# Sample tile of a hybrid encoder step: z, gates and dense stage as pairs of 64-column matmuls on the two halves of the partitions

## The chip, the cores and the metric

One Trainium2 chip, all 8 cores, each with its own rows of the prompt and one of the 8 sample sequences. The metric is the device time in microseconds (us) of the slowest core. Engines are named as in the profile: PE (TensorE, with PEld for its weight loads), DVE (VectorE), ACT (ScalarE), POOL (GpSimd), SP (the queue that issues most DMAs).

## The reference

One layer of a trunk with width 1024. Each row is normalised and projected by one matrix to 5376 columns: q, k, v of a window attention (mixer A), q, k, v of a band attention (mixer B), a z per mixer (512 each) and two merge gates (1024 each). Then, for the prompt (2 x 16384 rows) and for the sample (8 x 64 rows, with cached keys and values):

```
branch_a = (oa * silu(za)) @ w_o_win
branch_b = (ob * silu(zb)) @ w_o_band
h = h + (sigmoid(ga) * branch_a + sigmoid(gb) * branch_b) @ w_out
gate = sigmoid(rms_norm(h, g_ple) @ w_ple_gate)
return h + gate * (p @ w_ple)
```

## The kernel before

Each core has 4 halo tiles, 32 prompt tiles (main tiles 0 to 31) of 128 rows and, last, one sample tile that holds 64 rows in a tile of 128; its other 64 rows are zero padding. A tile passes three stages. `stage_P` (line 620) projects: q, k, v (part "q"), z ("z") and the gates ("g", "h"), each in pieces of 512 columns by `inproj_ct` (line 571): 8 matmuls that accumulate over the 1024 inputs in one PSUM bank (tile `psmm`, 5 banks). The stationary operand is the transposed activation (128 x 128), the moving operand the weight (128 x 512). `stage_A` (line 741) is the attention: per block of keys a score group (`pss`), an exponential on ACT into `ET`, for the nearest blocks a table multiply on DVE, then the product with v (`pso`); `finish` (line 769) normalises on DVE and multiplies into `zs` on POOL. `stage_Z` (line 846) is the dense stage: transposes of `zs` into `actT`, W_ow and W_ob with a gate each (DVE), the sum in `mbuf`, transposes, W_out, the residual add into `xb`, a cast, transposes, W_pg, a tanh on ACT, W_pl, two DVE steps and the store. The 1024 output columns go in two halves of 512, each its own bank and its own ACT and DVE instructions on all 128 partitions. Main tiles are transposed by DMA, the sample tile by PE (`transposes8`, line 853).

For the sample tile this makes 48 matmuls of 128x512 for z and gates, 4 + 4 per half for W_ow and W_ob, 8 per half for W_out and W_pg and 2 per half for W_pl: 100 in all.

The program order is written out at the end of `build` (lines 1088 to 1097): P of the sample tile, the cache loads (`stage_C`), A of the sample tile, Z of main tile 31, four copies of the caches from DRAM to DRAM (`cache_copies`, line 956, behind the last write of tile 31's `xb`), the sample tile's gates and its Z. A planner (`reschedule`, line 213) then reorders each engine's instructions by estimated costs; from main tile 29 on (`tail_from`, line 1076) what has the longest path behind it goes first. Each engine runs its list in order. A PSUM bank that an instruction reads counts as written by it, so that two readers of one bank run one after the other.

Of the kernel before, what the change touches and what calls it, by code (L numbers as in the profile page):

```python
# [373 lines left out]
def build(NT, stage=9):  # L374
    nc = bass.Bass("TRN2", target_bir_lowering=False, dynamic_dma_scratch_size=4096)
    S = Sched()
    TPC = NT * 128
    RA_, RB_ = 3, 6
    NXB = 3
# [3 lines left out]
    def din(name, shape):  # L383
        return nc.dram_tensor(name, list(shape), F32, kind="ExternalInput").ap()
# [65 lines left out]
    t1 = t1t[:]  # L450
# [5 lines left out]
    def v3(ap2, inner):  # L456
        return ap2.rearrange("p (a b) -> p a b", b=inner)
# [113 lines left out]
    def inproj_ct(t, col0, ncols):  # L571
# [48 lines left out]
    def stage_P(t, parts="xqzgh"):  # L620
# [88 lines left out]
        if "q" in parts:  # L709
            if not full:  # L710
                p_v()
                p_k()
                if needa:
                    p_a()
                p_tr(True, False)
            else:
                bank, br = inproj_ct(t, 0, 512)
                qknorm(t, bank, br, 0, 8, qkn[:, 0:512], "qkn_qa", 0, permute=True)
                p_a()
                bank, br = inproj_ct(t, 1280, 512)  # L720
# [20 lines left out]
    def stage_A(t):  # L741
# [12 lines left out]
        for mixer in ("A", "B"):  # L754
            kts = [vt - 1, vt] if mixer == "A" else [vt - 4, vt - 3, vt - 2, vt - 1, vt]
            units = []

            def pv(hh, n_):
                E, eres, sl = units[n_]
                calls = []  # L760
                for hq in range(4):
                    rhs = va[:, sl, hh, 0:65] if mixer == "A" else vb[:, sl, 2 * hq + hh, 0:65]
                    calls.append(("matmul", (obank[0:NQ, hq * 65:(hq + 1) * 65],
                                             E[:, hh * HQ + hq * NQ:hh * HQ + (hq + 1) * NQ], rhs),
                                  dict(start=(n_ == 0 and hq == 0), stop=(n_ == len(kts) - 1 and hq == 3),
                                       skip_group_check=True)))
                S.group("pe", calls, r=[eres, (f"va{sl}" if mixer == "A" else f"vb{sl}")], w=[ores])

            def finish(hh):
                o3 = obank[0:NQ, 0:260].rearrange("p (h e) -> p h e", e=65)  # L770
                q0 = 4 * (onc[0] % 2)
                on, onres = ont[onc[0] % 2][0:NQ, :], f"on{onc[0] % 2}"
                onc[0] += 1
                rdr = f"st_rd{q0}"
                rd = stq[0:NQ, q0:q0 + 4]
                if mixer == "A":
                    S.ins("dve", "tensor_tensor", out=rd, in0=o3[:, :, 64], in1=esink[0:NQ, 4 * hh:4 * hh + 4],
                          op=ALU.add, r=[ores, "esink"], w=[rdr])
# [15 lines left out]
            for n_, kt in enumerate(kts):
# [51 lines left out]
    def stage_Z(t, part=2):  # L846
# [286 lines left out]
def _make_in_maps(inp, NT):  # L1133
# [79 lines left out]
```

How the kernel before makes its waits and increments, by code:

```python
    def emit_stream(self, eng, e):  # L331
        seen = {}
        for o in self.streams[eng]:
            waits = {}
            for d in o.deps:
                if d.dma is None and d.eng == eng:
                    if eng == "pe" or not SAME_ENGINE_SYNC:
                        continue
                k = id(d.sem)
                if seen.get(k, -1) >= d.val:
                    continue
                if k not in waits or waits[k][1] < d.val:
                    waits[k] = (d.sem, d.val)
            wl = list(waits.values())
            for sem, val in wl:
                seen[id(sem)] = val
            hook = None
            if ATTACH_WAIT and wl and o.dma is None:
                s0, v0 = wl.pop()
                hook = (lambda inst, s0=s0, v0=v0: inst._wait_ge(s0, v0))
            for sem, val in wl:
                e.wait_ge(sem, val)
            res = o.fn(e, hook)
            if o.dma is not None:
                lst = res if isinstance(res, (list, tuple)) else [res]
                assert len(lst) == o.dma[1], (len(lst), o.dma)
                for i_ in lst:
                    i_.then_inc(o.sem, 16)
            elif o.signal:
                last = res[-1] if isinstance(res, (list, tuple)) else res
                last.then_inc(o.sem, 1)
# [761 lines left out]
        @block.sync  # L1123
        def _(e):
            S.emit_stream("sp", e)
            for k, tot in S.dma_tot.items():
                e.wait_ge(dsems[k], tot)
```

## Time and profile before

| | us |
|---|---|
| runs shown | 1210.99, 1305.68 (the median), 1320.73 |
| profiled execution, its own time | 1209.5 |
| span of its slowest core (core 4), from the first to the last instruction | 1207.9 |
| spans of the other cores | 1203.1 to 1207.2 |
| PE busy, core 4 | 1156.1 (96%) |
| DVE, ACT, POOL busy | 723.9, 650.8, 471.8 |

Times in the rows are us from the start of core 4's span. A matmul's row has the partitions and columns of its weights (128\*128: 128 rows, 128 columns), then what it streams (128x512: 512 columns). Matmuls overlap in the pipeline, so that n matmuls of one row begin one slot apart, and the last one's own duration stands at the end. PEclk is the share of TensorE's clock that was granted.

### The profile page before, as it was taken

What the parts mean: (1) busy time and instruction counts of PE and PEld (TensorE: products, weight loads), DVE (VectorE), ACT (ScalarE), POOL (GpSimd) and SP (SyncE); (2) the same over time, 40 slices, a digit from 0 to 9 for tenths busy, and PEclk for the clock granted to TensorE, in tenths of its full rate; (3) what the DMA queues carried; (4) which work ended last, traced back from release to release, by engine and by line L of the source; (5) the groups of instructions that cost most, each with busy time, mean ns of one, the idle gap of its engine ahead of it and who ended that gap; (6) DMA issues with size and microseconds to landing.
All of it is one profiled execution on the core that took longest, in us unless ns stands there. A gap on an engine that the chain in (4) does not pass through costs nothing.

```text
span 1207.9 us, 22110 instructions; the slowest of 8 cores (1203.1 to 1207.9 us)
## 1 busy us (share of the span) xinstructions
PE 1156.1 (96%) x8119; PEld 569.9 (47%) x8275; DVE 723.9 (60%) x1671; ACT 650.8 (54%) x997; POOL 471.8 (39%) x516
## 2 busy tenths in 40 slices
PE   5799999999999999999999999999999999999896
PEld 2455554444444444444444444444444444444442
DVE  2765756556566655566566555565656556766654
ACT  2676554555555455555555555555555555655452
POOL 3743223433344433443444333443444334544520
PEclk9899999999999999999999999999999999999998
DMA  9999412333343334333443333333433344444463
GB/s 177 211 179 173 87 47 72 58 75 59 74 86 81 76 81 82 75 70 64 81 87 78 78 82 78 78 66 66 83 85 76 77 86 92 100 70 90 86 80 90
DMA packets 170252, 106.84 MB, mean 88 GB/s; under 512 B 149024, under 2 KB 154272, under 8 KB 167680
## 3 DMA queue, kind: packets, MB, share of 16 engines
q1 hardware_dynamic: 152608, 71.30, 25.6%
q0 software_dynamic: 17536, 34.12, 17.8%
q8 instruction: 66, 1.08, 0.4%
q14 instruction: 42, 0.34, 0.1%
HBM read 80.56 MB, written 21.50 MB: 84 GB/s over the span
## 4 chain that ended last, share of the span: by engine, by line
PE 91%; DMA 2%; DVE 2%; issue 2%; POOL 1%; ACT 1%; DVEq 0%; ACTq 0%; SPq 0%; POOLq 0%
PE psmm L203 81%; PE pss L203 6%; PE pso L203 5%; DMA xb<-xe 2%; POOL st L190 1%; DVE st L190 0%; DVE qkn L190 0%; DVE xb L190 0%; DVE psmm L190 0%; DVE scr L190 0%; DVE stq L190 0%; DVE ET L190 0%; DMA actT<-mbuf 0%; ACT ET L190 0%; ACT t1t L190 0%
## 5 line engine op out<-in xcount | busy, mean ns | idle before, releaser
L203 PE MATMUL psmm<-W_in,xT 128*128 128x512 bf16 (+1 forms) x2726 | 633.1, 370 | 11.8 <-issue 7.6
L203 PEld LDWEIGHTS psmm<-W_in,xT 128*128 128x128 bf16 x2848 | 251.7, 98 | 251.7 <-issue 12.0
L190 POOL TENSOR_TENSOR st<-st,mhalf 128x8 f32<-128x8 f32 (+1 forms) x174 | 227.6, 1313 | 164.5 <-DVE st L190 161.1
L190 ACT ACTIVATE ET<-pss 128x1024 bf16<-128x1024 f32 (+1 forms) x220 | 221.5, 1007 | 124.2 <-PE pss L203 122.1
L190 ACT ACTIVATE tg<-psmm,st 128x512 bf16<-128x512 f32 x132 | 90.1, 687 | 168.1 <-PE psmm L203 168.1
L190 POOL TENSOR_TENSOR zs<-ont,zs 128x256 bf16<-128x256 f32 (+1 forms) x132 | 89.5, 678 | 216.3 <-DVE ont L190 216.2
L203 PE MATMUL psmm<-W_pg,actT 128*128 128x512 bf16 x515 | 122.2, 386 | 4.9 <-DVE qkn L190 3.0
L203 PE MATMUL psmm<-W_out,actT 128*128 128x512 bf16 x521 | 120.3, 379 | 1.8 <-ACT actT L190 0.7
L190 ACT ACTIVATE scr<-psmm 128x512 f32<-128x512 f32 (+1 forms) x137 | 70.4, 517 | 66.3 <-PE psmm L203 44.9
L190 DVE TENSOR_TENSOR ET<-ET,tabAs 128x1024 bf16<-128x1024 bf16 (+1 forms) x66 | 44.8, 679 | 97.4 <-ACT ET L190 96.5
L190 DVE SCALAR_TENSOR_TENSOR psmm<-t1t,psmm 128x512 f32<-128x512 f32 x66 | 43.0, 693 | 94.5 <-PE psmm L203 94.5
L190 DVE SCALAR_TENSOR_TENSOR xb<-psmm,xb 128x512 f32<-128x512 f32 x132 | 90.7, 687 | 12.2 <-PE psmm L203 11.0
L190 DVE TENSOR_TENSOR qkn<-psmm,st 128x512 bf16<-128x512 f32 (+1 forms) x137 | 80.4, 588 | 18.9 <-POOL st L190 15.9
L190 ACT ACTIVATE t1t<-psmm,stq 128x512 f32<-128x512 f32 x66 | 45.3, 687 | 84.4 <-PE psmm L203 82.3
L190 DVE TENSOR_REDUCE st<-scr 128x8 f32<-128x512 f32 (+1 forms) x137 | 77.4, 579 | 22.0 <-ACT scr L190 21.4
L203 PEld LDWEIGHTS psmm<-W_pg,actT 128*128 128x128 bf16 x528 | 51.9, 99 | 68.1 <-issue 4.2
L190 DVE TENSOR_TENSOR ET<-ET,tabBs 128x1024 bf16<-128x1024 bf16 (+1 forms) x66 | 46.0, 697 | 59.6 <-ACT ET L190 59.6
L203 PEld LDWEIGHTS psmm<-W_out,actT 128*128 128x128 bf16 x528 | 50.4, 98 | 61.3 <-DVE qkn L190 1.2
L203 PEld LDWEIGHTS pso<-vb,ET 128*128 128x128 bf16 (+1 forms) x1320 | 61.1, 98 | 37.3 <-issue 1.9
L190 DVE SCALAR_TENSOR_TENSOR t1t<-tg,psmm 128x512 f32<-128x512 bf16 x66 | 45.0, 686 | 38.6 <-PE psmm L203 38.5
L203 PE MATMUL pso<-vb,ET 128*128 128x65 bf16 (+1 forms) x1320 | 66.6, 194 | 0.5 <-DVE ont L190 0.5
L203 PE MATMUL pss<-qbT,kbT 64*128 64x128 bf16 (+1 forms) x1320 | 65.0, 218 | 1.0 <-ACT ET L190 1.0
(104 smaller groups left out, 1237.4 us busy)
## 6 DMA issues: line engine op xcount, KB each, us to landing
y<-xb SPq DMA_DIRECT2D x32, 512.0 KB, 2.6
xb<-xm SPq DMA_DIRECT2D x29, 512.0 KB, 3.9
W_in<-w_in POOLq DMA_DIRECT2D x10, 1024.0 KB, 27.0
xT<-xmT POOLq DMA_DIRECT2D x28, 256.0 KB, 3.9
xb<-xe POOLq DMA_DIRECT2D x2, 1536.0 KB, 13.6
pT<-pmT POOLq DMA_DIRECT2D x32, 64.0 KB, 2.4
W_out<-w_out POOLq DMA_DIRECT2D x2, 1024.0 KB, 63.0
W_pg<-w_pg POOLq DMA_DIRECT2D x2, 1024.0 KB, 59.2
```

Of the source, the lines that this page charges most:

```text
L190: inst = getattr(e, method)(*[_res(a_) for a_ in args], **{k_: _res(a_) for k_, a_ in kw.items()})
L203: last = getattr(e, m)(*[_res(a_) for a_ in a], **{k_: _res(a_) for k_, a_ in k.items()})
```

## The change

For the sample tile alone, z, gates and dense stage use a stationary operand of 64 columns (its 64 real rows). Two matmuls write the two halves of the partitions of one bank: for z, mixer A's 512 columns on partitions 0 to 63 and mixer B's on 64 to 127; for a gate, and for each product of the dense stage, output columns 0 to 511 on the lower and 512 to 1023 on the upper half. The number of matmuls stays 100; ACT and DVE then work on one 128x512 tile where they had two. Mixer B's attention writes partitions 64 to 127, and its `zs` multiply runs on DVE. The residual needs x in that split form: a second load (`xsp`, 256 KB, SP queue) overwrites half of `xb` once x has been squared for the norm. The sum of squares of the two halves is joined by a matmul of float32 with a 0/1 matrix (`pairm`). In `stage_Zs` the copy of a transposed tile is split between ACT and DVE, and the store is two DMAs. The host lays out `xs` with its rows twice and adds `xsp`.

```diff
+    def split_mm(bank, pairs, kc, r, bres, mark=()):
+        calls = []
+        for k_ in range(kc):
+            for i_, (lhs, rhs) in enumerate(pairs):
+                calls.append(("matmul", (bank[64 * i_:64 * i_ + 64, :], lhs(k_), rhs(k_)),
+                              dict(start=(k_ == 0), stop=(k_ == kc - 1), skip_group_check=True)))
...
+    def split_proj(t, cols):
...
+        split_mm(bank, [(lambda k_: xa[:, k_ * 128:k_ * 128 + 64], lambda k_, ri=ri: W_in[ri][:, k_, :]) for ri in ris],
+                 8, [xares] + [f"W_in_r{ri}" for ri in ris], bres)
...
+        if kind == "sample":
+            if "x" in parts:
+                S.ins("sp", "dma_start", out=X[:, 0:512], in_=xsp, w=[xres], dma=("ld_xsp", 1))
+            if "z" in parts:
+                bank, br = split_proj(t, (768, 2816))
...
+            if "g" in parts:
+                for gi in range(2):
+                    bank, br = split_proj(t, (3328 + gi * 1024, 3840 + gi * 1024))
...
+            P0 = 64 if (kind == "sample" and mixer == "B") else 0
...
-                S.ins("pool", "tensor_tensor", out=z_ap, in0=v3(on, 64), in1=z_ap, op=ALU.mult,
+                S.ins("dve" if P0 else "pool", "tensor_tensor", out=z_ap, in0=v3(on, 64), in1=z_ap, op=ALU.mult,
...
+    def stage_Zs(t):
...
+            S.ins("act", "copy", actT[:, o_:o_ + 256], trz[:, 0:256], r=[tres], w=[dres[0] + "0"], est=0.4)
+            S.ins("dve", "tensor_copy", out=actT[:, o_ + 256:o_ + 512], in_=trz[:, 256:512], r=[tres], w=[dres[0] + "1"],
...
+        bank, bres = sdense(W_ow, "W_ow", lambda k_: actT[:, k_ * 128:k_ * 128 + 64], ra, 4)
+        gate(0, bank, bres, t1[:, 0:512], ["t1_0"])
...
+        S.ins("dve", "scalar_tensor_tensor", out=X, in0=bank, scalar=0.25, in1=X, op0=ALU.mult, op1=ALU.add,
...
+        S.ins("pe", "matmul", sb_[:, 0:1], pairm, stq[:, 8:9], start=True, stop=True, r=["t1_1", "st_h"], w=[sbr], est=0.3)
...
+        for hf in range(2):
+            S.ins("sp", "dma_start", out=ys[:, hf * 512:(hf + 1) * 512], in_=X[hf * 64:(hf + 1) * 64, :], r=[xres],
+                  dma=("st_" + xres, 1))
```

The end of PE's list before, from the last W_pg matmuls of main tile 31 (128x512 x8) on; all `W_in,xT` rows here are the sample tile's z and gates:

```order
L203 MATMUL psmm<-W_pg,actT 128x512 x8
L203 MATMUL psmm<-W_in,xT 128x512 x2
L203 MATMUL psmm<-identb,zs 128x128 x4
L203 MATMUL psmm<-W_pl,pT 128x512 x2
L203 MATMUL psmm<-W_in,xT 128x512 x6
L203 MATMUL psmm<-W_ow,actT 128x512 x4
L203 MATMUL psmm<-W_ob,actT 128x512 x4
L203 MATMUL psmm<-W_in,xT 128x512 x8
L203 MATMUL psmm<-W_pl,pT 128x512 x2
L203 MATMUL psmm<-W_ow,actT 128x512 x4
L203 MATMUL psmm<-W_ob,actT 128x512 x4
L203 MATMUL psmm<-identb,mbuf 128x128 x4
```

Here 16 matmuls of the gates and 4 of tile 31's W_pl stand between the steps of the sample tile's dense stage. The same place in the change, from tile 31's W_pg to the end of PE's list:

```order
L203 MATMUL psmm<-W_pg,actT 128x512 x12
L203 MATMUL psmm<-identb,zs 128x128 x4
L203 MATMUL psmm<-W_pl,pT 128x512 x4
L203 MATMUL psmm<-W_ow,actT 64x512 x8
L203 MATMUL psmm<-W_ob,actT 64x512 x8
L203 MATMUL psmm<-identb,mbuf 128x128 x4
L203 MATMUL psmm<-W_out,actT 64x512 x16
L203 MATMUL psmm<-identb,mbuf 128x128 x4
L190 MATMUL psmm<-stq,t1t 128x1
L203 MATMUL psmm<-W_pg,actT 64x512 x16
```

All z and gate matmuls and the sample tile's W_pl now stand ahead of tile 31's W_pg, and nothing but tile 31's W_pl stands between the steps of the dense stage. On DVE the end of the list in the change, from the second gate of the sample tile on, reads:

```order
L190 SCALAR_TENSOR_TENSOR psmm<-tg,psmm 128x512
L190 TENSOR_TENSOR t1t<-identb 128x64
L190 TENSOR_TENSOR mbuf<-psmm,t1t 128x512
L190 SCALAR_TENSOR_TENSOR xb<-psmm,xb 128x512
L190 COPY actT<-psmm 128x256
L190 SCALAR_TENSOR_TENSOR xb<-psmm,xb 128x512
L190 COPY actT<-psmm 128x256
L190 TENSOR_SCALAR stq<-psmm 128x1
L190 SCALAR_TENSOR_TENSOR psmm<-t1t,psmm 128x512
L190 SCALAR_TENSOR_TENSOR xb<-psmm,xb 128x512
```

One instruction stands where the list before had two of each kind; the first `xb` row is still tile 31's, and one of the two steps that build `pairm` (`t1t<-identb`) stands between gate and sum.

## Rows read from the trace of the kernel before

**Rows 1.** The page: busy time by engine, and the chain that ended last.
```profile
span 1207.9 us, 22110 instructions; the slowest of 8 cores (1203.1 to 1207.9 us)
...
PE 1156.1 (96%) x8119; PEld 569.9 (47%) x8275; DVE 723.9 (60%) x1671; ACT 650.8 (54%) x997; POOL 471.8 (39%) x516
...
PE 91%; DMA 2%; DVE 2%; issue 2%; POOL 1%; ACT 1%; DVEq 0%; ACTq 0%; SPq 0%; POOLq 0%
```
**Rows 2.** Stretches at the end: length, busy PE PEld DVE ACT POOL, PEclk, DMA.
```profile
1157.45:1177.76 20.31, 20.00 (x180) 9.81 (x184) 9.76 (x26) 11.44 (x20) 3.42 (x6) 1.00 0.46 73
1177.76:1187.14 9.38, 8.60 (x46) 4.06 (x45) 6.41 (x10) 3.31 (x6) 0.33 (x1) 1.00 0.00 0
1187.14:1194.71 7.57, 4.64 (x28) 2.16 (x28) 3.51 (x7) 2.14 (x4) 0.13 (x1) 1.00 0.84 242
1194.71:1203.10 8.39, 5.93 (x19) 2.26 (x20) 2.58 (x4) 1.38 (x2) 0.41 (x1) 0.80 0.19 72
```
**Rows 3.** The same view, around the fall of the granted clock.
```profile
1186.30:1191.50 5.20, 3.95 (x22) 1.71 (x20) 2.58 (x5) 0.59 (x1) 0.00 (x0) 1.00 0.81 176
1191.50:1194.70 3.20, 0.81 (x9) 0.45 (x8) 1.75 (x5) 2.14 (x4) 0.12 (x1) 1.00 0.67 287
1194.70:1198.10 3.40, 3.17 (x8) 1.19 (x9) 0.00 (x0) 0.00 (x0) 0.42 (x1) 0.50 0.45 175
```
**Rows 4.** Timeline of PE: start, length, engine, line, operation, count.
```profile
1167.86 0.61 PE L203 MATMUL psmm<-W_in,xT 128*128 128x512 bf16 x2
1168.39 0.57 PE L203 MATMUL pso<-vb,ET 128*64 128x65 bf16 x12
...
1176.29 1.90 PE L203 MATMUL psmm<-W_pg,actT 128*128 128x512 bf16 x8
...
1194.71 2.74 PE L203 MATMUL psmm<-W_pg,actT 128*128 128x512 bf16 x6 [1.09 <-ACT actT L190]
```
**Rows 5.** Matmuls and weight loads by shape, 1153 to 1208: busy us, mean ns.
```profile
L203 PE MATMUL psmm<-W_in,xT 128*128 128x512 bf16 x53 | 13.9, 380 | 0.3 <-issue 0.2
...
L203 PE MATMUL pss<-qaT,kaT 64*128 64x256 bf16 x4 | 0.6, 279 | 0.0
...
L203 PEld LDWEIGHTS psmm<-W_in,xT 128*128 128x128 bf16 x56 | 4.8, 98 | 4.6
...
L203 PEld LDWEIGHTS pso<-vb,ET 128*64 128x64 bf16 x40 | 1.6, 110 | 1.7 <-issue 1.7
```
**Rows 6.** DVE and ACT by shape, 1153 to 1208: busy us, mean ns.
```profile
L190 DVE SCALAR_TENSOR_TENSOR xb<-psmm,xb 128x512 f32<-128x512 f32 x9 | 6.2, 688 | 1.7 <-PE psmm L203 1.6
...
L190 DVE COPY actT<-psmm 128x512 bf16<-128x512 bf16 x3 | 1.3, 425 | 3.6 <-PE psmm L203 3.6
...
L190 ACT ACTIVATE t1t<-psmm,stq 128x512 f32<-128x512 f32 x4 | 2.8, 688 | 6.6 <-PE psmm L203 6.6
...
L190 ACT COPY actT<-psmm 128x512 bf16<-128x512 bf16 x3 | 1.7, 579 | 2.3 <-PE psmm L203 2.3
...
L190 ACT CAST mbuf<-xb 128x512 bf16<-128x512 f32 x2 | 1.2, 619 | 5.4 <-DVE xb L190 5.4
...
L190 ACT ACTIVATE kaT<-psmm,cons_s 128x128 bf16<-128x128 bf16 x1 | 0.4, 368 | 1.3 <-PE psmm L190 1.3
```
**Rows 7.** Timeline: the squaring of the sample's x, and SP's queue.
```profile
1129.75 1.05 ACT L190 ACTIVATE scr<-xb 128x1024 bf16<-128x1024 f32 x1
...
1126.47 0.33 SPq L190 DMA_DIRECT2D vband<-scr  x1
1133.79 2.54 SPq L190 DMA_TRANSPOSE actT<-mbuf  x2
...
1190.06 0.59 SPq L190 DMA_DIRECT2D vws<-cvw  x1
1203.16 0.50 SPq L190 DMA_DIRECT2D ys<-xb  x1
```
**Rows 8.** DMA issues, 1183 to 1208: KB, us from issue to landing.
```profile
vws<-cvw SPq DMA_DIRECT2D x1, 32.0 KB, 9.5
```

More of the change, by code:

```diff
@@ L387, in dout @@
         return nc.dram_tensor(name, list(shape), F32, kind="ExternalOutput").ap()
-    xe = [din(f"xe{i}", [128, 3 * D]) for i in range(2)]; xm = din("xm", [TPC, D]); xs = din("xs", [128, D])
+    xe = [din(f"xe{i}", [128, 3 * D]) for i in range(2)]; xm = din("xm", [TPC, D]); xs = din("xs", [128, D]); xsp = din("xsp", [128, 512])
     xmT = din("xmT", [TPC, D]); xsT = din("xsT", [128, D])
@@ L581, in inproj_ct @@
         return bank, bres_
+    def split_mm(bank, pairs, kc, r, bres, mark=()):
[4 more added lines that the diff above has]
+                              dict(start=(k_ == 0), stop=(k_ == kc - 1), skip_group_check=True)))
+            if k_ % 4 == 3 or k_ == kc - 1:
+                S.group("pe", calls, r=r, w=[bres] + list(mark), est=0.22 * len(calls) / 2)
+                calls = []
+    def split_proj(t, cols):
+        bank, bres = next_mm()
+        xa, xares = xT_of(t)
+        ris = [WPIECES.index((c_, c_ + 512)) for c_ in cols]
+        split_mm(bank, [(lambda k_: xa[:, k_ * 128:k_ * 128 + 64], lambda k_, ri=ri: W_in[ri][:, k_, :]) for ri in ris],
+                 8, [xares] + [f"W_in_r{ri}" for ri in ris], bres)
+        return bank, bres
     def next_scr():
@@ L724, in stage_P @@
                 p_tr(True, True)
+        if kind == "sample":
[3 more added lines that the diff above has]
+                bank, br = split_proj(t, (768, 2816))
+                tz, tzres = next_scr()
+                S.ins("act", "activation", out=tz, in_=bank, func=AF.Tanh, scale=rxh, r=[br, rxr], w=[tzres], est=0.69)
+                S.ins("dve", "scalar_tensor_tensor", out=zs[par][:, 0:512], in0=tz, scalar=1.0, in1=bank,
+                      op0=ALU.add, op1=ALU.mult, r=[tzres, br], w=[f"zs{par}{m_}{i_}" for m_ in "AB" for i_ in range(2)])
+            if "g" in parts:
+                for gi in range(2):
+                    bank, br = split_proj(t, (3328 + gi * 1024, 3840 + gi * 1024))
+                    S.ins("act", "activation", out=tg[par][:, gi * 512:(gi + 1) * 512], in_=bank, func=AF.Tanh,
+                          scale=rxh, r=[br, rxr], w=[f"tg{par}_{gi}"], est=0.69)
+            return
         if "z" in parts and full:
@@ L756, in stage_A @@
             units = []
+            P0 = 64 if (kind == "sample" and mixer == "B") else 0
+            PS = slice(P0, P0 + NQ)
             def pv(hh, n_):
@@ L762, in pv @@
                     rhs = va[:, sl, hh, 0:65] if mixer == "A" else vb[:, sl, 2 * hq + hh, 0:65]
-                    calls.append(("matmul", (obank[0:NQ, hq * 65:(hq + 1) * 65],
+                    calls.append(("matmul", (obank[P0:P0 + NQ, hq * 65:(hq + 1) * 65],
                                              E[:, hh * HQ + hq * NQ:hh * HQ + (hq + 1) * NQ], rhs),
@@ L769, in finish @@
             def finish(hh):
-                o3 = obank[0:NQ, 0:260].rearrange("p (h e) -> p h e", e=65)
+                o3 = obank[PS, 0:260].rearrange("p (h e) -> p h e", e=65)
                 q0 = 4 * (onc[0] % 2)
-                on, onres = ont[onc[0] % 2][0:NQ, :], f"on{onc[0] % 2}"
+                on, onres = ont[onc[0] % 2][PS, :], f"on{onc[0] % 2}"
                 onc[0] += 1
                 rdr = f"st_rd{q0}"
-                rd = stq[0:NQ, q0:q0 + 4]
+                rd = stq[PS, q0:q0 + 4]
                 if mixer == "A":
-                    S.ins("dve", "tensor_tensor", out=rd, in0=o3[:, :, 64], in1=esink[0:NQ, 4 * hh:4 * hh + 4],
+                    S.ins("dve", "tensor_tensor", out=rd, in0=o3[:, :, 64], in1=esink[PS, 4 * hh:4 * hh + 4],
                           op=ALU.add, r=[ores, "esink"], w=[rdr])
@@ L781, in finish @@
                     S.ins("dve", "reciprocal", out=rd, in_=o3[:, :, 64], r=[ores], w=[rdr])
-                S.ins("dve", "tensor_scalar", out=rd, in0=rd, scalar1=rx[0:NQ, :], scalar2=None, op0=ALU.mult,
+                S.ins("dve", "tensor_scalar", out=rd, in0=rd, scalar1=rx[PS, :], scalar2=None, op0=ALU.mult,
                       r=[rdr, rxr], w=[rdr])
@@ L787, in finish @@
                     yc = hh * 256
-                    z_ap = v3(zs[par][0:NQ, yc:yc + 256], 64)
+                    z_ap = v3(zs[par][PS, yc:yc + 256], 64)
                 else:
-                    z_ap = zs[par][0:NQ, 512:1024].rearrange("p (hq two d) -> p two hq d", two=2, d=64)[:, hh]
-                S.ins("pool", "tensor_tensor", out=z_ap, in0=v3(on, 64), in1=z_ap, op=ALU.mult,
+                    z_ap = zs[par][PS, (0 if P0 else 512):(512 if P0 else 1024)].rearrange("p (hq two d) -> p two hq d", two=2, d=64)[:, hh]
+                S.ins("dve" if P0 else "pool", "tensor_tensor", out=z_ap, in0=v3(on, 64), in1=z_ap, op=ALU.mult,
                       r=[onres, f"zs{par}{mixer}{hh}"], w=[f"zs{par}{mixer}{hh}"], est=0.67)
@@ L996, in Z @@
         S.cur = ("Z", t["li"])
-        stage_Z(t, part)
+        if t["kind"] == "sample":
+            stage_Zs(t)
+        else:
+            stage_Z(t, part)
     m = mains
@@ L1175, in _make_in_maps @@
                 hm[:, i] = NEG
-        xs_ = np.zeros((128, D), np.float32); xs_[:64] = xsm[k]
+        xs_ = np.concatenate([xsm[k], xsm[k]], axis=0)
+        xsp_ = np.concatenate([xsm[k][:, 0:512], xsm[k][:, 512:1024]], axis=0)
         ps_ = np.zeros((128, PLE), np.float32); ps_[:64] = psm[k]
```

55 lines of the change are left out of this document (54 added, 1 removed).

## The prediction

> **What bounds the kernel now.** I read the page first: PE is busy 96% of the span and carries 91% of the chain that ended last [rows 1]. The change touches only the sample tile, whose work stands at the very end, so the question is what bounds the last 55 us of 1207.9. The view of stretches answers it [rows 2]. Up to 1187 PE is full (20.00 of 20.31, then 8.60 of 9.38): there an instruction of PE costs its whole length and other engines cost nothing. From 1187.14 to the end PE is busy 4.64 of 7.57 and 5.93 of 8.39: there nothing but the sample tile is left and each step waits for the one before, so ACT and DVE count as much as PE.
>
> The timeline of PE gives the price of a matmul [rows 4]: eight take 1.90, one 0.38 [rows 5], so a slot is (1.90 - 0.38) / 7 = 0.217, and from the end of the last slot to the next engine's start I count 0.2 (0.38 - 0.217 and some hundredths of hand-over). At the lower clock six take 2.74, the last about 0.63: (2.74 - 0.63) / 5 = 0.42 per slot. When that came is in [rows 3]: with PE busy 3.95 of 5.20 the granted clock was full (2.4 GHz), after 3.20 with 0.81 busy it stood at 0.50 (1.2 GHz) for the 3.40 in which W_pg began. Seven slots at 0.42 in place of 0.217 cost about 1.5 here.
>
> **Two matmuls in one slot?** No row shows two matmuls on the two column halves. The nearest are the score matmuls on the two row halves: four of 279 ns are busy 0.6 together [rows 5], two pairs of 0.28, so the two of a pair run at once. The products with v (128\*64) use one column half only and follow each other at (0.57 - 0.2) / 11 = 0.034, the 27 ns of 65 columns and a little [rows 4]. The price of a pair thus lies between 0.217 (as with row halves) and 0.434 (one after the other); I take 0.217. The Trainium skill speaks for the lower end (TensorE: Matmul & The Clock Gate, "Measured speedup vs the span model"): three column tiles of 32 gained 2.38 of 3. By that ratio a pair would take about 0.27, and the sum below would come out some 2.5 higher; no run here shows it.
>
> **The change, part by part.** Time zero is the end of tile 31's last W_pg slot, 1176.29 + 8 x 0.217 = 1178.03 [rows 4].
>
> *Ahead of it.* 48 z and gate matmuls were split: 8 ahead of the first score, 24 from there to zero, 16 behind zero. In the change all 48 lie between first score and zero as 24 slots, with W_pl as 2 more. So this stretch holds as much PE work as before plus 0.4, and begins earlier by the four slots (0.9) that left its front. New are waits that the gate matmuls covered: behind the last score, product waits for exponential and table multiply, with only W_pl beside, about 0.9 (exponential 0.6, multiply 0.4 and hand-overs, less the W_pl slots). The three come to +0.4; I count 0, with -1 to +1.5 as ends. Fewer tanh and DVE steps cost nothing back here, since PE covers them. Mixer B's multiply goes to DVE: 0.4 to 0.7, beside twelve W_pg slots (2.6).
>
> *Zero to W_out: before 9.11* (1187.14 - 1178.03). After: transposes 0.22, two W_pl slots 0.43, 0.2, a DVE step of 0.69 [rows 6] that stands ahead of the copy, half a copy (0.28; a whole one is 0.425) and hand-over: W_ow at 1.9. Eight pairs for W_ow and W_ob 1.74, 0.2, gate 0.69, one `pairm` step 0.2, sum 0.69, hand-over: 5.45. Transposes 0.42, then the ACT half copy (0.45, between 0.37 for 128 columns and 0.58 for 512) and the DVE half 0.28, one after the other as they read one bank: W_out at 6.7. Saves 2.4.
>
> *W_out to W_pg: before 7.57* [rows 2]. After: pairs 1.74, 0.2, residual 0.69, cast 0.62, transposes 0.42, ACT half copy 0.45 behind a squaring that is half as wide (+0.3), DVE half 0.28, hand-overs 0.2: 4.9. Saves 2.7. The small float32 matmul has no row; 0.2 to 1 us, hidden beside the copies up to some 0.5, then DVE and POOL behind it lie beside W_pg. I take 0.
>
> *W_pg to the last DVE step: before 8.39* [rows 2], of which 1.5 is clock. After: pairs 1.74, 0.2, tanh 0.69, two DVE steps 1.38, hand-overs 0.1: 4.1. Saves 4.3, W_pl being long done.
>
> *Clock.* In the change PE does 0.22 of transposes in the 3.0 us between W_ob and W_out, and 0.22 and the small matmul in the 3.2 between W_out and W_pg. Both are like the stretch after which the clock fell [rows 3]; before, only one was. Free of it the 1.5 is in the saving above; I charge 1.5 for each of W_out and W_pg, 3.0, with 0 and 3.4 (16 slots at 0.42) as ends.
>
> *Store and loads.* Two stores of half the size are issued one behind the other: +0.5 [rows 7], 0 to 0.6. The copies of the caches land at 1190.06 + 9.5 = 1199.6 even if they start no earlier [rows 7, 8]; the last store, issued near 1197.3, needs the 4.7 that it needs now (1203.16 to 1207.9), so they end nothing, until the other savings reach some 9. The new load of x waits on SP for the squaring, which ends near 1130.9 with its read-out; it takes 0.33 as its like did and SP's next work is at 1133.79 [rows 7]: hidden with 2.6 to spare.
>
> Sum: 0 - 2.4 - 2.7 - 4.3 + 3.0 + 0.5 = -5.9. The profiled execution took 1209.5, near the lowest of the runs shown (1210.99) and 96 under their median of 1305.68; the forecast is for an execution like it: 1209.5 - 5.9 = 1203.6.
>
> **Rivals.**
> - *Pairs run one after the other.* Place: every pair. Ahead of zero 26 slots more, 5.6, of which 0.9 falls into the new wait: +4.7; behind it 24 more, +5.2. Sum -5.9 + 9.9 = +4.0, 1213.5: slower than before, as the split copies, the clock and the second store are still paid. It decides from the point where the second matmul of a pair adds 5.9 / 9.9 of a slot, 0.13. For it: no row shows column halves side by side. Against it: row halves do.
> - *A weight load in the open.* A load of 64 columns in this mode lasts 110 ns, one of 128 columns 98 [rows 5]. If each pair waited for one, 50 x 0.11 = 5.5, less 0.9 in the new wait: -5.9 + 4.6 = -1.3, 1208.2. Against it: the products with v follow each other at 0.034 with such loads, so these are hidden there. The Trainium skill has the rule that this rests on (TensorEngine Tiling (Array Packing), "Gotcha 2: Feature Incompatibilities"): column tiling switches off Fast Weight Load. The trace agrees in that half the columns take no less time to load.
> - *The clock stays up* through W_out and W_pg: 3.0 comes back, 1200.6. Against it is [rows 3]; for it, that the PE work is in shorter bursts with gaps that I only estimate, and cores may differ in it (their spans run from 1203.1 to 1207.9 [rows 1]).
>
> **How the numbers follow.** The forecast has 0.65 (its own range 1201.5 to 1206), the open load 0.13, one after the other 0.12, the clock that stays up 0.10. From 1199 (clock up and the first stretch 1 shorter) to 1211 (half the serial case left out) holds 8 of 10. Two per cent of the profiled time is 24 us, about what a measurement of this kernel can tell from no change; no case comes near it, since all the work touched lies in the last 55 us and the largest single term is 5.6. So within 2% has 0.97, faster 0.01, slower 0.02.
>
> **What would show it.** Right: in the changed profile eight pairs at about 1.9 us (sixteen starts, two per 0.217); W_out some 6.7 behind tile 31's last W_pg slot; one tanh and two DVE steps behind W_pg; a clock of 0.50 over parts of W_out and W_pg. Wrong: sixteen matmuls of W_out over 3.5 us at full clock; a wait of PE on a bank or on `zs` ahead of tile 31's W_pg longer than 1.5; the transposes at 1133.79 late; a last landing that is a cache copy.

## The result and the profile after

The changed kernel took 1203.74, 1203.88, 1204.28 and 1204.35 us, median 1204.1; the kernel before, run beside it, 1210.12 and 1210.99. The ratio is 0.9946, 95% interval 0.9922 to 0.997: 6.5 us, about half a per cent. (The median of 1305.68 shown for before holds runs in which the cores of one or both dies had a lower granted clock; such runs are left out of every comparison here.) A second series gave 0.9944 (0.9929 to 0.996). The forecast was 1203.6, 1199 to 1211.

The page answers to [rows 1]: the span is 5.1 shorter and PE's busy time 8.0.

```profile
span 1202.8 us, 22087 instructions; the slowest of 8 cores (1197.3 to 1202.8 us)
...
PE 1148.1 (95%) x8113; PEld 567.5 (47%) x8265; DVE 719.0 (60%) x1667; ACT 647.0 (54%) x993; POOL 469.7 (39%) x514
```

PE's timeline of the slowest core (core 0), to be read beside [rows 4]; in brackets PE's idle time ahead of the row and what ended it:

```profile
1172.31 0.29 PE L203 MATMUL pss<-qbT,kbT 64*128 64x64 bf16 x8
...
1174.10 0.31 PE L203 MATMUL pso<-vb,ET 128*64 128x65 bf16 x4 [0.83 <-DVE ET L190]
...
1178.84 0.39 PE L203 MATMUL psmm<-identb,zs 128*128 128x128 bf16 x4
1179.07 1.03 PE L203 MATMUL psmm<-W_pl,pT 128*128 128x512 bf16 x4
1180.77 1.05 PE L203 MATMUL psmm<-W_ow,actT 128*64 128x512 bf16 x8 [0.68 <-DVE actT L190]
1181.66 1.03 PE L203 MATMUL psmm<-W_ob,actT 128*64 128x512 bf16 x8
1184.28 0.40 PE L203 MATMUL psmm<-identb,mbuf 128*128 128x128 bf16 x4 [1.59 <-DVE mbuf L190]
1185.46 2.92 PE L203 MATMUL psmm<-W_out,actT 128*64 128x512 bf16 x16 [0.79 <-DVE actT L190]
1189.95 0.61 PE L203 MATMUL psmm<-identb,mbuf 128*128 128x128 bf16 x4 [1.56 <-ACT mbuf L190]
1190.57 0.59 PE L190 MATMUL psmm<-stq,t1t 128*128 128x1 f32 x2
1191.40 3.62 PE L203 MATMUL psmm<-W_pg,actT 128*64 128x512 bf16 x16 [0.24 <-DVE actT L190]
```

Eight matmuls on the two halves (W_ow) take 1.05, which is what four of full width take (W_pl, 1.03): a pair costs one slot, (1.05 - 0.40) / 3 = 0.217. The sixteen of W_out and of W_pg last 2.92 and 3.62, though W_out at the full clock is 1.92 (below). The view of stretches, with the columns of [rows 2], has the reason in its PEclk column:

```profile
1178.84:1185.46 6.62, 3.56 (x29) 1.56 (x27) 5.34 (x11) 1.32 (x3) 0.00 (x0) 1.00 0.00 0
1185.46:1188.40 2.94, 2.92 (x16) 1.02 (x16) 0.00 (x0) 0.00 (x0) 0.00 (x0) 0.63 1.37 312
1188.40:1191.40 3.00, 1.20 (x6) 0.85 (x7) 1.04 (x3) 1.61 (x4) 0.00 (x0) 0.50 0.72 306
1191.40:1195.10 3.70, 3.62 (x16) 1.26 (x16) 0.01 (x1) 0.00 (x0) 0.54 (x1) 0.50 0.40 159
```

The clock is granted at 0.63 over W_out and at 0.50 (1.2 GHz) over all of W_pg. The cores differ in this: on seven of the eight W_out or W_pg lasts longer than at the full clock, but core 4, with the same gaps ahead of them (1.59, 0.79 and 1.56), kept it through both:

```profile
1181.99 1.92 PE L203 MATMUL psmm<-W_out,actT 128*64 128x512 bf16 x16 [0.79 <-DVE actT L190]
...
1186.71 1.92 PE L203 MATMUL psmm<-W_pg,actT 128*64 128x512 bf16 x16 [0.23 <-DVE stq L190]
```

DVE's timeline of core 0 has the last two steps and SP's the store:

```profile
1195.90 0.69 DVE L190 SCALAR_TENSOR_TENSOR psmm<-t1t,psmm 128x512 f32<-128x512 f32 x1 [4.49 <-ACT t1t L190]
1196.63 0.69 DVE L190 SCALAR_TENSOR_TENSOR xb<-psmm,xb 128x512 f32<-128x512 f32 x1
```
```profile
1197.40 1.14 SPq L190 DMA_DIRECT2D ys<-xb  x2
```

In the prediction's own stretches (zero is the end of tile 31's last W_pg slot: 1178.03 before, 1178.84 after, where the transposes of `zs` follow at once):

| stretch | before | forecast | after | change |
|---|---|---|---|---|
| W_pg of tile 30 to zero | 38.70 | 38.7 | 37.63 | -1.07 |
| zero to W_out | 9.11 | 6.7 | 6.62 | -2.49 |
| W_out to W_pg | 7.57 | 4.9 + 1.5 clock | 5.94 | -1.63 |
| W_pg to the last DVE step's end | 8.39 | 4.1 + 1.5 clock | 5.92 | -2.47 |
| that end to the end of the span | 4.80 | 5.3 | 5.48 | +0.68 |
| sum | 68.57 | 62.7 | 61.59 | -6.98 |

The span fell by 5.1 and not by 7.0 because core 0 was late before any of this began: tile 30's W_pg starts at 1141.21, on core 4 of the kernel before at 1139.33.

```profile
1141.21 5.31 PE L203 MATMUL psmm<-W_pg,actT 128*128 128x512 bf16 x16 [2.99 <-DVE qkn L190]
```
```profile
1139.33 5.31 PE L203 MATMUL psmm<-W_pg,actT 128*128 128x512 bf16 x16 [2.99 <-DVE qkn L190]
```

Those 1.88 arose in the head, which the change does not touch. No run separates what of them is mere spread between cores (in before that row starts between 1136.78 and 1139.33). The rows show one cause, the stretch from 59.80 on core 0 after (first fence) and on core 4 before (second):

```profile
59.80:63.20 3.40, 3.15 (x11) 1.54 (x13) 1.85 (x5) 1.58 (x5) 2.63 (x3) 0.50 0.96 161
```
```profile
59.80:63.20 3.40, 3.35 (x20) 1.63 (x19) 2.58 (x6) 2.83 (x9) 2.50 (x4) 1.00 1.02 176
```

Core 0 did 11 matmuls there at half the clock where the other did 20. No core of the profiled run of before had this stretch; of after one had, and it became the slowest. Two cores have a low clock there in each of e7 and e12 too, which keep the old sample tile, so the change does not bring it. The mean span of the eight cores, which depends less on such a core, fell by 7.0 (1205.8 to 1198.8), near the sum.

### The profile page after: what moved, and what is told of

The parts are those of the page before. It is cut to its first block, busy times and chain, and to the rows that moved or that the text cites. A ratio compares the mean times of both kernels' runs of the same rounds, so it can differ in the third digit from the quotient of the medians.

```text
span 1202.8 us, 22087 instructions; the slowest of 8 cores (1197.3 to 1202.8 us)
## 1 busy us (share of the span) xinstructions
PE 1148.1 (95%) x8113; PEld 567.5 (47%) x8265; DVE 719.0 (60%) x1667; ACT 647.0 (54%) x993; POOL 469.7 (39%) x514
## 4 chain that ended last, share of the span: by engine, by line
PE 91%; DMA 3%; DVE 3%; issue 2%; POOL 1%; ACT 1%; DVEq 0%; ACTq 0%; SPq 0%; POOLq 0%
PE psmm L203 80%; PE pss L203 6%; PE pso L203 5%; DMA xb<-xe 1%; POOL st L190 1%; DMA identb<-ident 1%; DVE qkn L190 0%; DVE st L190 0%; DMA qkn<-ckb 0%; DVE psmm L190 0%; DVE xb L190 0%; DVE ET L190 0%; DVE stq L190 0%; ACT ET L190 0%; DMA actT<-mbuf 0%
## 5 line engine op out<-in xcount | busy, mean ns | idle before, releaser
L203 PE MATMUL psmm<-W_in,xT 128*128 128x512 bf16 (+2 forms) x2729 | 628.8, 370 | 11.7 <-issue 7.7
L203 PEld LDWEIGHTS psmm<-W_in,xT 128*128 128x128 bf16 (+1 forms) x2848 | 251.8, 98 | 249.1 <-issue 13.9
L203 PE MATMUL psmm<-W_pg,actT 128*128 128x512 bf16 (+1 forms) x516 | 120.4, 391 | 4.0 <-DVE qkn L190 3.0
L203 PE MATMUL psmm<-W_out,actT 128*128 128x512 bf16 (+1 forms) x521 | 119.2, 384 | 1.5 <-DVE actT L190 0.8
L203 PEld LDWEIGHTS psmm<-W_pg,actT 128*128 128x128 bf16 (+1 forms) x528 | 51.3, 101 | 65.7 <-DVE qkn L190 3.5
L203 PEld LDWEIGHTS psmm<-W_out,actT 128*128 128x128 bf16 (+1 forms) x528 | 50.1, 99 | 60.5 <-DVE qkn L190 1.2
```

Source lines behind the costliest of these rows:

```text
L203: last = getattr(e, m)(*[_res(a_) for a_ in a], **{k_: _res(a_) for k_, a_ in k.items()})
```

## The experiments

Times are medians of the runs that the comparison uses. "Again" is the changed kernel run beside e1, e2 and e3, as their yardstick. The other runs come from two further series on other chips, beside the kernel before alone, so the ratios compare them better than the times. The intervals of e2, e3, e4, e6, e8 and e10 overlap that of "again": what those edits do is read from the traces.

| run | time | ratio to before (95%) |
|---|---|---|
| again | 1203.8 | 0.9944 (0.9929 to 0.996) |
| halves in runs (e1) | 1210.4 | 0.9993 (0.9983 to 1.0003) |
| fillers (e2) | 1202.7 | 0.9936 (0.9921 to 0.9952) |
| one DVE copy (e3) | 1203.1 | 0.9935 (0.9917 to 0.9953) |
| late gate (e4) | 1205.8 | 0.9952 (0.9936 to 0.9969) |
| fillers, early cache copies (e6) | 1202.6 | 0.9935 (0.9915 to 0.9955) |
| fillers in before (e7) | 1210.5 | 0.9996 (0.9986 to 1.0006) |
| five edits (e8) | 1203.0 | 0.9935 (0.9918 to 0.9952) |
| gate halves in runs of 16 (e9) | 1208.1, one run | none |
| SP's waits ahead (e10) | 1203.4 | 0.9943 (0.9927 to 0.9958) |
| best (e11) | 1197.9 | 0.9897 (0.9881 to 0.9913) |
| SP's waits ahead, in before (e12) | 1210.2 | 1.0 (0.999 to 1.0009) |

**The yardstick.** 

> The changed kernel a second time, as the reference of this series. All theories: 1204 us (1203.5 to 1204.5). If the low clock near the end is a matter of the work on PE, W_out and W_pg are again at 0.50 of the clock on most cores; if it came by chance on that chip, on fewer than three of eight.

Measured 1203.03 to 1205.27. The low clock was there again: on its slowest core W_out and W_pg of sixteen last 2.87 and 3.63, and on seven of eight cores one of them or both last longer than 1.92 (core 1 has 1.92 for both).

**Are the two of a pair at once? (e1, e9)** All matmuls of the lower half first, then all of the upper:

```diff
-        for k_ in range(kc):
-            for i_, (lhs, rhs) in enumerate(pairs):
+        seq = [(k_, i_) for i_ in range(2) for k_ in range(kc)]
+        for n_, (k_, i_) in enumerate(seq):
```

> The same matmuls, banks, engines and lists, but in each group of eight or sixteen all matmuls of the lower half of the partitions go first and then all of the upper half, so that no two neighbours write different halves (but for one place in the middle of a bank). Theory (the two matmuls of a pair run at once, and the saving rests on that): up to 26 slots more ahead of the end of tile 31's W_pg and 24 behind it, 50 x 0.217 = 10.9 less 0.9 that falls into the new wait = +9.9 on 1204.1, and up to 2.7 back if a busier PE keeps its clock: 1211 to 1214; eight matmuls of W_ow last 1.9 in place of 1.05. Rival (the saving comes from the halved steps of ACT and DVE and from the new order alone): 1203.5 to 1205.

Measured 1210.4, +6.6, and as slow as before: without the pairing the gain is gone. My figure was too high, and the detail that I gave for W_ow was wrong. How much the halved steps of ACT and DVE give by themselves e1 does not tell. PE's timeline of e1:

```profile
1171.49 4.29 PE L203 MATMUL psmm<-W_in,xT 128*64 128x512 bf16 x23
...
1184.18 1.06 PE L203 MATMUL psmm<-W_ow,actT 128*64 128x512 bf16 x8 [0.68 <-DVE actT L190]
...
1188.90 4.47 PE L203 MATMUL psmm<-W_out,actT 128*64 128x512 bf16 x16 [0.79 <-DVE actT L190]
```

W_ow, four of the lower half and then four of the upper, still lasts 1.06: four slots. The last 24 of the gates (8, 8 and 8 behind one another: the row of 23 and one before it) take 20 slots and not 12: the 23 start within (4.29 - 0.38) / 0.217 = 18 slots, so they fill 19, and one stands before. In the single records of a bank's 16 one half runs alone for four matmuls, then four of each half start side by side, then the other half runs alone. So the upper half may start while up to four of the lower half are still to come. That explains the figure: of the 50 shared slots e1 loses 28 (8 of z, where the two eights are parted by a score, 12 of the gates, 4 each of W_out and W_pg), and 28 x 0.217 = 6.1. (The 4.47 of W_out is mostly at half the clock, and is not used for this.) e9 puts this to the test with the gates' 16 lower halves ahead of the 16 upper ones:

```diff
-                for gi in range(2):
-                    bank, br = split_proj(t, (3328 + gi * 1024, 3840 + gi * 1024))
+                for i_ in range(2):
+                    for gi in range(2):
...
+                        S.group("pe", [("matmul", (gb[gi][0][64 * i_:64 * i_ + 64, :], xa[:, k_ * 128:k_ * 128 + 64], W_in[ri][:, k_, :]),
```

> The changed kernel, with the four halves of the two gates issued in runs of 8 of one kind of half: 16 matmuls on the lower half of the partitions (two banks), then 16 on the upper. The run with halves issued 4 and 4 cost no slot more than pairs, the one with 8 and 8 cost 4 of 8 (12 slots in place of 8). Theory (the upper half may start up to four matmuls ahead of the lower half's end, each half in its own order): 32 matmuls take 28 slots, 6.1 us, in place of 16 (3.5): the start of the gate matmuls to the last score 2.6 later, and the time 1206.4. Rival (what decides is whether the two halves of one bank lie within 16 matmuls, or both halves run at once however far apart): 24 slots or fewer, 1205.5 or less. Other rival (all in the order of issue, and the overlap before was of the weight load only): 32 slots.

```profile
1168.66 1.67 PE L203 MATMUL psmm<-W_in,xT 128*64 128x512 bf16 x7
...
1170.74 4.29 PE L203 MATMUL psmm<-W_in,xT 128*64 128x512 bf16 x23
```

The first eight stand alone (8 slots), the 24 take 20: 28, as expected, so four and no more overlap. The single run gave 1208.1 against 1206.4 expected, which settles nothing; its stretch from the first gate matmul (1168.42) to the last score (1174.97) is 2.4 longer than in "again" (1167.93 to 1172.06), of 2.6 expected.

**Is it the gaps that cost the clock? (e2)** Matmuls whose result nobody reads fill the three gaps:

```diff
...
+        def filler(n, after):
+            S.group("pe", [("matmul", (ps_s[:, 0:512], ident[:], W_out[:, i_, 0:512]), dict(start=True, stop=True))
+                           for i_ in range(n)], r=[after, "ident", "W_out0"], w=["pss0"], est=0.22 * n)
...
+        filler(6, "m_ob")
...
+        filler(2, "m_tr")
...
+        filler(5, "m_out")
...
```

> The changed kernel with 13 matmuls of 128x512 added into the bank of the scores, which nobody reads: 6 behind W_ob, 2 behind the transposes of mbuf, 5 behind W_out, each in a gap in which PE waited (1.59, 0.79 and 1.56 us), so that PE is idle for no more than some 0.3 us at a stretch between W_ob and W_out and between W_out and the transposes. Theory (the clock falls because PE is mostly idle in these gaps): W_out and W_pg run at the full clock, 2.92 and 3.62 become 1.9 each, 2.7 saved: 1201.4 (1200.5 to 1202.5). Rival 1 (the clock doesn't hang on these gaps): 1204 to 1205. Rival 2 (matmuls of 64 columns at the end lower the clock, busy or not): W_pg still at 3.4 or more, 1203 to 1205.

PE's timeline and the stretch over W_pg:

```profile
1184.74 1.92 PE L203 MATMUL psmm<-W_out,actT 128*64 128x512 bf16 x16 [0.36 <-DVE actT L190]
1186.59 1.25 PE L203 MATMUL pss<-W_out,identb 128*128 128x512 bf16 x5
...
1189.46 1.92 PE L203 MATMUL psmm<-W_pg,actT 128*64 128x512 bf16 x16 [0.24 <-DVE actT L190]
```
```profile
1189.46:1191.40 1.94, 1.92 (x16) 0.82 (x16) 0.01 (x1) 0.00 (x0) 0.54 (x1) 1.00 0.00 0
```

The clock is 1.00 over both, and on every one of the eight cores both sixteens last 1.92; both rivals fall. As core 4 of the changed kernel shows, the gaps do not bring the clock down each time; with the gaps filled it fell on no core. This also gives the stretches free of the clock: 6.62 from zero to W_out, 4.72 (1184.74 to 1189.46) to W_pg, 4.22 to the last DVE end (1193.68), against 6.7, 4.9 and 4.1 in the forecast. The clock thus cost core 0 of the changed kernel 1.22 + 1.70 = 2.9, of 3.0 charged. Yet the time fell by only 1.1, within intervals that overlap, and 1202.7 lies outside the range expected: the span now ends 7.7 behind the last DVE step. The DMA view from 1183 on has the reason:

```profile
ys<-xb SPq DMA_DIRECT2D x2, 128.0 KB, 5.0
kws<-ckw SPq DMA_DIRECT2D x1, 32.0 KB, 11.7
vws<-cvw SPq DMA_DIRECT2D x1, 32.0 KB, 10.7
```

The cache copies still fill the DMA engines when the store comes, which takes 5.0 to land; in the changed kernel it takes 2.3. The copies had been hidden behind the slow clock. That they are the cause e6 tests.

**Cache copies out of the way (e6).**

```diff
-    cache_copies([f"xb{t['li'] % NXB}"])
+    cache_copies(["m_sc"])
```

> The filler matmuls of the run before (13, in the three gaps), and the four cache copies from DRAM to DRAM start behind the last score group of the sample tile (near 1172) in place of behind the last write of tile 31's xb (near 1184). Theory (with the clock up the store is issued at 1193.8 while the cache copies, which land at 1199.3, still hold the DMA engines, so the span ended 7.7 behind the last DVE step in place of 5.5): with the copies out of the way the end is 5.3 behind the last DVE step, the span 1199 and the time 1200.5 (1199.8 to 1201.2). Rival 1 (the stores are slow by themselves at that place): 1202.5 to 1203. Rival 2 (the copies hold up the transposes by DMA of tile 31 and its store): W_pg of tile 31 late by 1 us or more, 1203 or above.

The store lands in 2.4 again, the span ends 5.4 behind the last DVE step (1194.19 to 1199.6), and tile 31 is not late (20.45 from the first score to zero, 20.38 after): the theory's mechanism is shown. The time is not settled, and no better than that of e2: 1201.18 for the profiled run, as expected, but 1202.60 and 1203.36 for the other two.

```profile
ys<-xb SPq DMA_DIRECT2D x2, 128.0 KB, 2.4
```

**The clock in the kernel before (e7).** Seven fillers behind the sample tile's last W_out matmul:

```diff
...
+        if kind == "sample":
+            filler(7, "m_out")
...
```

> The kernel before, with 7 filler matmuls of 128x512 into the bank of the scores behind the last W_out matmul of the sample tile, in a gap of 1.3. Theory (in the kernel before the low clock took 1.5 of W_pg, and it came because PE was mostly idle ahead of it): W_pg at the full clock on nearly all cores, W_pg to the last DVE step 6.9 in place of 8.4, time 1211.0 - 1.5 = 1209.5. Rival (the clock falls all the same, since the gap of 1.1 ahead of W_pg stays): 1211.

```profile
1194.72 1.67 PE L203 MATMUL pss<-W_out,identb 128*128 128x512 bf16 x7
1196.23 0.61 PE L203 MATMUL psmm<-identb,mbuf 128*128 128x128 bf16 x8
1197.91 3.63 PE L203 MATMUL psmm<-W_pg,actT 128*128 128x512 bf16 x16 [1.07 <-ACT actT L190]
1201.37 1.03 PE L203 MATMUL psmm<-W_pl,pT 128*128 128x512 bf16 x4
```

From the first W_pg matmul to W_pl it is 3.46 in place of 5.13 (1194.71 [rows 4] to 1199.84), and W_pg to the last DVE end 6.7 in place of 8.39: 1.7 in the trace. The time fell by 0.5, and the interval runs from -1.7 to +0.7: inconclusive. The profiled run's slowest core began tile 30's W_pg at 1142.64, 3.3 later than core 4 before.

**One copy or two halves? (e3)** One DVE copy of 512 columns in place of 256 on ACT and then 256 on DVE.

```diff
-            S.ins("act", "copy", actT[:, o_:o_ + 256], trz[:, 0:256], r=[tres], w=[dres[0] + "0"], est=0.4)
-            S.ins("dve", "tensor_copy", out=actT[:, o_ + 256:o_ + 512], in_=trz[:, 256:512], ...
+            S.ins("dve", "tensor_copy", out=actT[:, o_:o_ + 512], in_=trz[:, 0:512], ...
```

> The copy of a transposed tile is one DVE instruction of 512 columns in place of 256 on ACT and then 256 on DVE. In the changed kernel's chain the two take 0.38 + 0.30 and a hand-over of 0.03; one of 512 took 0.44 before. Theory (the two halves run one after the other, so the split loses time): 0.3 saved ahead of W_out and 0.3 ahead of W_pg, and ahead of W_ow 0.4 to 0.7, as the planner now puts the copy ahead of a step of main tile 31: -1.0 to -1.3, 1202.8 to 1203.1. Rival (DVE is the busier engine, and the longer copy holds up its other steps): 1204 to 1204.5.

Measured 1203.1, -0.7; the intervals of the two overlap, so the trace must decide. DVE's timeline:

```profile
1180.73 0.42 DVE L190 COPY actT<-psmm 128x512 bf16<-128x512 bf16 x1 [1.48 <-PE psmm L203]
...
1185.39 0.68 DVE L190 SCALAR_TENSOR_TENSOR xb<-psmm,xb 128x512 f32<-128x512 f32 x1
1185.99 0.41 DVE L190 COPY actT<-psmm 128x512 bf16<-128x512 bf16 x1
```

Ahead of W_pg, transposes to first matmul fell from 1.45 to 1.14, the 0.3 expected; and ahead of W_ow 0.75 was won (1.93 to 1.18 from the transposes on). But the two `xb` steps of tile 31, which DVE did earlier or in its idle time before, now stand among the gates, where W_ow to the next transposes grew by 0.40 (3.51 to 3.91), and ahead of the copy for W_out, which won 0.12 and not 0.3. Theory and rival each had a share.

**The wait behind the last score (e4).** The second gate's matmuls may start only behind the last score.

```diff
...
-                    bank, br = split_proj(t, (3328 + gi * 1024, 3840 + gi * 1024))
+                    bank, br = split_proj(t, (3328 + gi * 1024, 3840 + gi * 1024), ["m_sc"] if gi else [])
...
```

> The changed kernel, but the second gate's 16 matmuls may start only behind the last score group, so that they and not an idle PE stand between that score and its product with v; its tanh then stands behind the last exponential on ACT and no longer ahead of it. Theory (the wait of 0.83 of PE for ET behind the last score is new and lies on the path, and 0.69 of it is the tanh that holds up the exponential): the wait shrinks to 0.2 or less, the first score to the transposes of zs lasts 20.4 - 0.7 = 19.7, the time 1203.1. Rival (other waits behind it, for actT by DMA or for the product's DVE steps, take its place): 20.2 to 20.4 and 1203.8.

Measured 1205.8 and 20.94 from the first score to the transposes (1159.16 to 1180.10): no gain. The rival holds in kind (another wait takes the place of the first), but the stretch is longer than its 20.2 to 20.4 too. The view of PE's waits in that stretch:

```profile
PE pso L203 <- DVE ont L190: 1.1, 1, 1.1
```

The wait for `ET` is gone and one of 1.07 for `ont` stands in its place: both halves of the heads use one bank, and the second half's products wait until DVE has read the first. In the change the same wait was covered by four W_pg matmuls, which now stand behind it.

**Everything at once, and what sets the end (e8, e10 to e12).** e8 takes e6 with e3 and e4 and issues the second half of the store on ACT's queue:

```diff
...
-            S.ins("sp", "dma_start", out=ys[:, hf * 512:(hf + 1) * 512], in_=X[hf * 64:(hf + 1) * 64, :], r=[xres],
+            S.ins("act" if hf else "sp", "dma_start", out=ys[:, hf * 512:(hf + 1) * 512], in_=X[hf * 64:(hf + 1) * 64, :], r=[xres],
...
```

> All together in the changed kernel: fillers, cache copies behind the last score, the second gate behind the last score, one copy by DVE per transposed tile, the second half of the store issued by ACT at the same time as the first by SP. Theory: the single gains add up, 1203.8 - 2.9 (clock) - 0.7 (cover) - 0.8 (copies) - 0.5 (store) = 1198.9 (1198 to 1200). Rival (the end is then set by another landing, the store of tile 31's y or a cache copy): 1200 to 1201.5.

Measured 1203.0, above the theory's range and the rival's. First score to the last DVE end is 34.8 (38.9 after), so the tail did gain 4, but the end came 7.2 behind it (1194.23 to 1201.4). The view of one source line, SP's waits for all DMA semaphores at the program's end, in e8 (first), in the changed kernel and in the kernel before:

```profile
L1239 SPq EVENT_SEMAPHORE  x74: 17/17/17, 1197.0 to 1201.1; - x74
```
```profile
L1233 SPq EVENT_SEMAPHORE  x72: 17/17/17, 1198.6 to 1202.5; - x72
```
```profile
L1127 SPq EVENT_SEMAPHORE  x71: 17/17/17, 1203.7 to 1207.6; - x71
```

In the changed kernel 72 waits, one each 0.05 though nearly all were met long ago, begin when SP has issued its last store and run to the end of the span; in before it is 71. In e8 ACT's store is the first of them, so all 74 stand behind its landing. With them moved ahead of the store:

```diff
...
+            late = [k for k in S.dma_tot if k.startswith(("st_", "kv"))]
+            def pre():
+                for k, tot in S.dma_tot.items():
+                    if k not in late:
+                        e.wait_ge(dsems[k], tot)
+            S.emit_stream("sp", e, pre, ("Z", samp["li"]))
+            for k in late:
+                e.wait_ge(dsems[k], S.dma_tot[k])
```

> The changed kernel, in which SP waits for all DMA semaphores but those of stores and caches ahead of the last two stores in place of behind them. In the changed kernel 73 such waits of 0.05 stand behind the last store's issue (1198.24 to 1202.3), while the store itself has landed at 1200.0. Theory (these waits, not the landing, set the end, and so the 0.6 of the second store's issue): the end comes 3.4 behind the last DVE step in place of 5.5, the time 1201.7 (1201 to 1202.3). Rival (the store's landing and a fixed closing set the end): 1203.5 to 1204.3.

Last DVE end to the end of the span: 3.9 (1197.86 to 1201.8), not 5.5; of the 2.1 expected 1.5 came. 16 waits are left and take 2.4, more than 16 x 0.05, so I take it (it is argued) that the store now binds by its landing.

```profile
L1238 SPq EVENT_SEMAPHORE  x56: 17/17/17, 1190.1 to 1193.3; - x56
...
L1241 SPq EVENT_SEMAPHORE  x16: 17/17/17, 1199.1 to 1201.5; - x16
```

The time did not fall clear of the noise (1202.21 to 1203.98, a ratio of 0.9943 against 0.9944): the slowest core had the late head once more, tile 30's W_pg at 1142.24.

> The kernel before with the same move of SP's waits. It has one store of the full width, issued at 1203.16, so the end is then its landing and the few waits left: 2.9 behind the last DVE step in place of 4.8, 1211.0 - 1.9 = 1209.1. Against the changed kernel with the same move this gives what the change is worth with the closing out of the way: theory -7.2 (the change's 6.6 up to the last DVE step, and the second store's 0.6), rival -6.6.

In before the end came 4.0 behind the last DVE step, not 4.8 and not the 2.9 expected; the time is that of before (1.0). With the move in both, the change is worth 6.9 (means 1203.2 against 1210.1), which does not tell 7.2 from 6.6.

> The changed kernel with fillers, cache copies behind the last score, one copy by DVE per transposed tile, the second half of the store on ACT, and SP's waits ahead of the store (the second gate as in the change). Theory: the first score to the last DVE step as in the run with all of these but the waits (34.8), the end 3.2 behind it in place of 7.2: 1203.0 - 4.0 = 1199.0 (1198.3 to 1200). Rival (the slowest core is set by a head that another core's low clock makes late, so that the tail's saving shows only in part): 1200 to 1201.5.

Measured 1197.21, 1197.73, 1198.10 and 1200.81: ratio 0.9897 (0.9881 to 0.9913), wholly below the changed kernel's interval. This version beats both kernels, by 6 and by 12.5 us. The profiled run was the 1200.81, whose core 2 was the slowest by 2.8, with a low clock in the head and again at 1175.9, behind waits of PE of 0.83 and 0.95; from first score to last DVE end it took 36.9. The other seven took 34.4 to 34.9 for that, as expected, and ended at 1192.2 to 1196.5. On all eight the end came some 4 behind the last DVE step, not 3.2. Three runs lie up to 1.1 below the theory's range, the profiled one in the rival's.

```profile
core 2: 1199.3 us, clock 0.992
...
core 7: 1196.5 us, clock 0.994
```

## Why the prediction was right, and where it was not

The step that failed stands under *Ahead of it*: "as much PE work as before plus 0.4", and with it the term that I counted as 0. It measured -1.07, the largest miss of the sum.

*Ahead of zero.* I had 8 of the z and gate matmuls ahead of the first score and 24 from there to zero. PE's list has 4 and 28: of the two rows of four ahead of the first score, the one at 1154.70 belongs to v (columns 2304 to 2816 of the projection), which the change does not split and which stands there after it too, at 1157.50. The rows of before (first fence) and after, up to the first score:

```profile
1154.70 1.03 PE L203 MATMUL psmm<-W_in,xT 128*128 128x512 bf16 x4
...
1156.49 1.03 PE L203 MATMUL psmm<-W_in,xT 128*128 128x512 bf16 x4
1157.45 0.28 PE L203 MATMUL pss<-qaT,kaT 64*128 64x256 bf16 x2
```
```profile
1157.50 1.03 PE L203 MATMUL psmm<-W_in,xT 128*128 128x512 bf16 x4
1158.46 0.28 PE L203 MATMUL pss<-qaT,kaT 64*128 64x256 bf16 x2
```

So 28 slots became 24 and 2 of W_pl, -0.43 and not +0.4. The four slots out of the front came as said (W_pg of tile 30 to the first score: 18.12 before, 17.25 after, -0.87), and so did the new wait (0.83, of 0.9). From the first score to zero PE is busy 19.09 of 20.40, before 20.29 of 20.60: -1.2, or about -1.0, since the idle 0.18 put down to "issue" stands where W_pg shows 3 of its 4 matmuls and is rather a matmul without a record than a wait. Of this the count is 0.43 and the transposes of `zs`, which now stand behind zero, 0.22. The last 0.4 I can only argue: z and gate matmuls have the products' shape (128\*64), so that the changes of shape of about 0.1 in [rows 4] fall away beside them. That part of the cause stays open.

- *Two matmuls in one slot*: right, 0.217 a pair. "One after the other" and "a weight load in the open" are both out: the eight of W_ow last 1.05. The ratio of the Trainium skill (TensorE: Matmul & The Clock Gate, "Measured speedup vs the span model"), for three tiles of 32 columns, does not carry over to two of 64: by it I estimated 0.27 for a pair, and two halves gave 2.0 of 2 here. The loss of Fast Weight Load, which the Trainium skill states for column tiling (TensorEngine Tiling (Array Packing), "Gotcha 2: Feature Incompatibilities"), cost nothing that a row shows.
- *Zero to W_out, W_out to W_pg, W_pg to the last step*: 6.7, 4.9 and 4.1 forecast without the clock, 6.62, 4.72 and 4.22 measured in e2.
- *Clock*: 3.0 charged, 2.9 measured on core 0 (1.22 and 1.70, each forecast as 1.5), and e2 shows that it stays up when the gaps are filled. But I had it fall once for each of W_out and W_pg and come back between, as in [rows 3]; on core 0 it fell in W_out and stayed low through a W_pg in which PE was busy 3.62 of 3.70. The rival of the clock that stays up came true on core 4.
- *Store*: +0.5 forecast, +0.68 measured, for a reason that I did not see. I read the 4.7 from the store's issue to the end as its landing. The end of the span is not the landing but the 72 waits behind the issue (e8, e10), 71 in before; the second issue of 0.6 delays these. The cache copies "end nothing, until the other savings reach some 9" held: with 2.9 more saved than the 7.0 they held up the end (e2, e6).
- *The head* was in no term: by the rows at 59.80 a core may lose some 1.9 there to the clock, and the slowest of eight cores is often one that did. It nearly cancelled the term ahead of zero (+1.88 - 1.07), so that 1203.6 stands so near to 1204.1 by luck; by the parts alone the sum was off by a microsecond (-5.9 against -6.98).
- *What can be told from no change*: I put it at about two per cent. Half a per cent was told from none here: the interval ends at 0.997.

## What to carry to other kernels

A tile with 64 rows can send two matmuls of 512 columns through PE in one slot, if they write different halves of the partitions and stand no more than four apart in PE's list; ACT and DVE then have one step where they had two. Where work shrinks so far that PE idles between dependent steps, the clock can take part of the gain back (2.9 on core 0 here), and a few idle matmuls in the gaps win it again. It shows in the time only when what the end waits for is dealt with too: here 72 waits for transfers long done, and copies that had been hidden. With the fillers, the single copy and the store on two queues, all of it was worth 6 us (e11), about as much as the change itself; no one of these edits alone changed the time clear of the noise.

## What was not expected of the hardware

- The two halves keep their own order: groups of 4 and 4 cost nothing over pairs, 8 and 8 cost 12 slots in place of 8, 16 and 16 cost 28 in place of 16 (e1, e9). The Trainium skill says that tiles operate independently (TensorEngine Tiling (Array Packing), "Key Properties"); the runs agree, up to four matmuls ahead and no further.
- A wait for a semaphore already met costs SP 0.05 us, and 72 of them 3.9.
- The advice of the Trainium skill to use both ScalarE and VectorE to empty PSUM (TensorEngine Tiling (Array Packing), "PSUM Bottleneck") did not pay here for a single bank: the program lets readers of one bank run one after the other, and one copy of 0.42 beat 0.38 + 0.30 (0.3 less ahead of W_pg in e3).
